# Layer-0 attention with scores made two steps at a time, caches loaded in four parts, and the first queries in the same program block

### What does this kernel compute?

```python
def diff_weights(q, k, lam, mask):
    s = jnp.einsum("bqhcd,bkhcd->bhcqk", q, k).astype(jnp.float32) * (HEAD_DIM ** -0.5)
    if mask is not None:
        s = jnp.where(mask, s, NEG_INF)
    p = jax.nn.softmax(s, axis=-1)
    return p[:, :, 0] - lam * p[:, :, 1]
...
        if l < N_A:
            hn = rmsnorm(h, g_attn[l])
            q, k, v = jnp.split(hn @ w_a_qkv[l], 3, axis=-1)
            q = rope(q.reshape(nb, ns, A_HEADS, 2, HEAD_DIM), pos)
            k = rope(k.reshape(nb, ns, A_HEADS, 2, HEAD_DIM), pos)
            ...
            if prompt:
                o = diff_attn_prompt(q, k, v, lam)
            else:
                k_all = jnp.concatenate(
                    [cache_a_k[l].reshape(nb, past, A_HEADS, 2, HEAD_DIM), k], axis=1)
                v_all = jnp.concatenate([cache_a_v[l], v], axis=1)
                o = diff_attn_full(q, k_all, v_all, lam)
            o = rmsnorm(o, a_subln[l]) * (1.0 - lam0)
            h = h + o.reshape(nb, ns, D_MODEL) @ w_a_o[l]
```

### What does the change do?

The core loop of TensorE in `phase_a0` makes the scores of two steps one behind the other, then values of one step, the projection matmuls of both steps, and values of the other step. GpSimd loads a unit's cached keys and values in four parts each, at steps 2, 8, 14 and 20 of the unit that uses them, where it loaded them whole at the start of a unit. `phase_q0` runs in the same program block as the phases behind it (its body is otherwise as before but for PSUM banks and some buffers' places), and the turning of its last two query tiles comes after the first projection matmuls of `phase_a0`.

```diff
+        def turn_queries(e, t):
+            pt = obank(t % 2).bitcast(BF16)
+            e.wait_ge(qrot_done.sem, t + 1)
+            if t >= 2:
+                e.wait_ge(b_done.sem, t - 1)
+            for kc in range(8):
+                ins = e.transpose(pt[:, kc * 128:(kc + 1) * 128], qr[t % 2][:, kc * 128:(kc + 1) * 128], ident[:])
+            ins.then_inc(*qt_done.up())
...
-                    for t in range(NT + 3):
-                        if t < NT:
-                            turn_rows(t)
-                        if 1 <= t <= NT:
-                            project(t - 1)
-                        if t >= 3:
-                            turn_queries(t - 3)
+                for t in range(NT + 1):
+                    if t < NT:
+                        turn_rows(t)
+                    if t >= 1:
+                        project(t - 1)
+                    if t >= 3:
+                        turn_queries(e, t - 3)
...
-                def load_cache(u):
-                    if u:
+                def load_cache(u, x):
+
+                    if u and x == 0:
                         e.wait_ge(pv_done.sem, pv_done.at(A0_NS * u))
-                    e.dma_start(out=CK[:], in_=cakt_d[u]).then_inc(*ck_in[0].up())
-                    e.dma_start(out=CV[:], in_=cavx_d[u]).then_inc(*cv_in[0].up())
+                    e.dma_start(out=CK[:, x, :], in_=cakt_d[u][:, x, :]).then_inc(*ck_in[0].up())
+                    e.dma_start(out=CV[:, x, :, :], in_=cavx_d[u][:, x, :, :]).then_inc(*cv_in[0].up())
...
-                    if g == 2:
-                        load_cache(0)
-                    for f in A0_DONE[g - 1]:
-                        if f % 9 == 8 and f // 9 + 1 < 8:
-                            load_cache(f // 9 + 1)
+                    if 0 <= g < A0_G and g % A0_NS in (2, 8, 14, 20):
+                        load_cache(g // A0_NS, g % A0_NS // 6)
...
                 for g in range(-5, 0):
                     fill(g)
+                    if g < -3:
+
+                        turn_queries(e, g + 20)
+                e.wait_ge(qprod_done.sem, qprod_done.at(0))
+                e.wait_ge(b_done.sem, b_done.at(0))
                 scores(0)
                 scores(1)
-                for g in range(A0_G):
+
+                for g in range(0, A0_G, 2):
                     if g + 2 < A0_G:
                         scores(g + 2)
+                        scores(g + 3)
+                    values(g)
                     fill(g)
-                    values(g)
+                    fill(g + 1)
+                    values(g + 1)
...
-        phase_q0(load_w0, grow0, xn0, junk0, Wq, tcq, tsq, qr, lamb, lamt)
         with nc.Block() as block:
+            phase_q0(block, load_w0, grow0, xn0, junk0, Wq, tcq, tsq, qr, lamb, lamt)
             phase_a0(block, load_w0, KT0, Vx, PT, W0, CK0, CV0, OC, SQ, ON0, TC, TS, KST0, VST0, K16, Wo0)
```

More of the change, by code:

```diff
@@ L320, in pool_load_w @@
                 e.dma_start(out=dst[:, i * 2:(i + 1) * 2, :], in_=v[:, i * 2:(i + 1) * 2, :]).then_inc(*into.up())
-        def phase_q0(load_w, grow, xn, junk, Wq, tcq, tsq, qr, lamb, lamt):
-            r4 = "p (g c f) -> p g c f"
[L327 to L393, removed]
-                        if t < NT:
[L395 to L414, removed]
-                        if 1 <= t <= NT:
[L416 to L430, removed]
-                        for kc in range(8):
[L432 to L441, removed]
-                            for kc in range(8):
-                                ins = e.matmul(PS_S[t % 2][:, nh, :], A[:, kc, t * 128:(t + 1) * 128],
-                                               Wq[:, kc, nh * 512:(nh + 1) * 512], start=(kc == 0), stop=(kc == 7))
-                        ins.then_inc(*q_done.up())
-                    def turn_queries(t):
-                        pt = obank(2 + t % 2).bitcast(BF16)
-                        e.wait_ge(qrot_done.sem, qrot_done.at(t + 1))
-                        if t >= 2:
-                            e.wait_ge(b_done.sem, b_done.at(t - 1))
-                        for kc in range(8):
-                            ins = e.transpose(pt[:, kc * 128:(kc + 1) * 128], qr[t % 2][:, kc * 128:(kc + 1) * 128], ident[:])
-                        ins.then_inc(*qt_done.up())
-                    e.wait_ge(ident_in.sem, ident_in.at(1))
-                    for t in range(NT + 3):
-                        if t < NT:
-                            turn_rows(t)
-                        if 1 <= t <= NT:
-                            project(t - 1)
-                        if t >= 3:
-                            turn_queries(t - 3)
@@ new lines, in turn_queries, with phase_q0, _, load_x @@
+        def turn_queries(e, t):
[6 more added lines that the diff above has]
+            ins.then_inc(*qt_done.up())
+        def phase_q0(block, load_w, grow, xn, junk, Wq, tcq, tsq, qr, lamb, lamt):
+            r4 = "p (g c f) -> p g c f"
+            @block.sync
+            def _(e):
+                def load_x(t):
+                    e.dma_start(out=h[:, t, :], in_=x_d[t * 128:(t + 1) * 128, :]).then_inc(*x_in[t].up())
+                e.dma_start(out=lamb[:], in_=alam_d.partition_broadcast(128)).then_inc(*lamb_in.up())
+                load_x(0)
+                e.dma_start(out=grow[:], in_=g_attn_d[0].partition_broadcast(128)).then_inc(*grow_in.up())
+                load_x(1)
+                e.dma_start(out=cs[:], in_=cs_d).then_inc(*cs_in.up())
+                for t in range(2, NT):
+                    if t == 5:
+                        e.wait_ge(w_in[0].sem, w_in[0].at(4))
+                    load_x(t)
+                e.dma_start(out=gsubr[:], in_=asub_d.partition_broadcast(128)).then_inc(*gsub_in.up())
+            @block.gpsimd
+            def _(e):
+                e.dma_start(out=ident[:], in_=ident_d).then_inc(*ident_in.up())
+                pool_load_w(e, Wq, wqkv_d[:, 0:D], w_in[0])
+                e.dma_start(out=mkl[:], in_=mkl_d).then_inc(*pat_in.up())
+                e.dma_start(out=mkr[:], in_=mkr_d).then_inc(*pat_in.up())
+                e.wait_ge(w_in[0].sem, w_in[0].at(4))
+                load_w(e, 0)
+                load_w(e, 1)
+                for t in range(NT):
+                    tc, ts, dst = [x[t % 2][:].rearrange(r4, c=2, f=32) for x in (tcq, tsq, qr)]
+                    e.wait_ge(qprod_done.sem, qprod_done.at(2 * t + 2))
+                    if t >= 2:
+                        e.wait_ge(qt_done.sem, qt_done.at(t - 1))
+                    e.tensor_tensor(dst[:, :, 0, :], tc[:, :, 0, :], ts[:, :, 1, :], ALU.subtract)
+                    e.tensor_tensor(dst[:, :, 1, :], tc[:, :, 1, :], ts[:, :, 0, :], ALU.add).then_inc(*qrot_done.up())
+            @block.vector
+            def _(e):
+                def norm(t):
+                    dve_reciprocal(e, t)
+                    if t == 0:
+                        e.wait_ge(grow_in.sem, grow_in.at(1))
+                    if t >= 2:
+                        e.wait_ge(xt_done.sem, xt_done.at(t - 1))
+                    e.wait_ge(rstd_done.sem, rstd_done.at(t + 1))
+                    e.scalar_tensor_tensor(xn[t % 2][:], h[:, t, :], rstd[:, t:t + 1], grow[:], ALU.mult, ALU.mult).then_inc(*xn_done.up())
+                def products(t):
+                    cosb = cs[:, t, 0:32].unsqueeze(1).unsqueeze(1).broadcast_to([128, 16, 2, 32])
+                    sinb = cs[:, t, 32:64].unsqueeze(1).unsqueeze(1).broadcast_to([128, 16, 2, 32])
+                    src = PS_S[t % 2][:].rearrange("p a (g c f) -> p (a g) c f", c=2, f=32)
+                    e.wait_ge(q_done.sem, q_done.at(t + 1))
+                    if t >= 2:
+                        e.wait_ge(qrot_done.sem, qrot_done.at(t - 1))
+                    e.tensor_tensor(tcq[t % 2][:].rearrange(r4, c=2, f=32), src, cosb, ALU.mult).then_inc(*qprod_done.up())
+                    e.tensor_tensor(tsq[t % 2][:].rearrange(r4, c=2, f=32), src, sinb, ALU.mult).then_inc(*qprod_done.up())
+                e.memset(eps[:], EPS).then_inc(*eps_set.up())
+                e.wait_ge(lamb_in.sem, lamb_in.at(1))
+                e.tensor_tensor(lamt[:, 0:64], lamb[:, 0:64], lamb[:, 64:128], ALU.mult).then_inc(*lam_step.up())
+                e.tensor_tensor(lamt[:, 64:128], lamb[:, 128:192], lamb[:, 192:256], ALU.mult).then_inc(*lam_step.up())
+                e.wait_ge(lam_step.sem, lam_step.at(2))
+                e.reduce_sum(lams[:, 0:1], lamt[:, 0:64], AX.X).then_inc(*lam_step.up())
+                e.reduce_sum(lams[:, 1:2], lamt[:, 64:128], AX.X).then_inc(*lam_step.up())
+                e.wait_ge(lam_exp.sem, lam_exp.at(1))
+                e.tensor_tensor(neglam[:], lams[:, 3:4], lams[:, 2:3], ALU.subtract).then_inc(*lam_step.up())
+                e.wait_ge(lam_step.sem, lam_step.at(5))
+                e.tensor_scalar(neglam[:], neglam[:], -LAM0, 1.0, ALU.add, ALU.mult)
+                for t in range(NT + 2):
+                    if t < NT:
+                        norm(t)
```

(74 more changed lines are left out.)

### What does the profiler show before the change?

How to read it: one execution, slowest core, us unless ns; L and a number is a source line. 1 busy time by engine, 2 the same in 40 slices (tenths; PEclk the granted TensorE clock), 3 DMA queues, 4 the chain that set the end, 5 groups by cost and what they waited for, 6 DMA issues and landing times.

```text
span 2018.5 us, 44139 instructions; the slowest of 8 cores (2004.0 to 2018.5 us)
## 1 busy us (share of the span) xinstructions
PE 1872.0 (93%) x15840; PEld 1043.9 (52%) x15840; DVE 783.3 (39%) x1598; ACT 850.1 (42%) x1267; POOL 690.6 (34%) x975
## 2 busy tenths in 40 slices
PE   3978889999989999999999988999999999999998
PEld 1556656666654444444444445666644444444443
DVE  3954444554446312121113445566654111211134
ACT  2646666666773311112123435666744112111233
POOL 3654444454441432425233401111103324243321
PEclk9989899999999999999999999999989999999999
DMA  9325656654568440504114673465575505022012
GB/s 207 63 45 96 108 99 111 112 101 84 101 130 135 79 78 1 84 1 61 28 47 70 80 103 59 81 97 88 107 124 100 83 1 84 1 35 50 1 73 105
DMA packets 243539, 157.05 MB, mean 78 GB/s; under 512 B 169728, under 2 KB 213248, under 8 KB 241152
## 3 DMA queue, kind: packets, MB, share of 16 engines
q0 software_dynamic: 61104, 75.83, 25.3%
q1 hardware_dynamic: 182224, 78.40, 17.6%
HBM read 166.82 MB, written 31.98 MB: 98 GB/s over the span
## 4 chain that ended last, share of the span: by engine, by line
PE 75%; DMA 7%; DVE 3%; ACT 3%; issue 3%; POOL 1%; SPq 1%; DVEq 0%; ACTq 0%; POOLq 0%
PE pss L1362 23%; PE pso L1344 23%; PE pss L1196 6%; PE pso L802 5%; PE pso L733 4%; PE pss L762 4%; PE pso L1070 3%; DMA av<-VST 3%; PE pso L1063 3%; DMA A<-xn 2%; PE pss L1117 2%; ACT PT L714 2%; ACT PT L1015 1%; PE pso L1149 1%; DMA KT<-K 1%
## 5 line engine op out<-in xcount | busy, mean ns | idle before, releaser
L1260 POOL TENSOR_TENSOR H<-RL 128x512 bf16<-128x512 f32 (+1 forms) x320 | 291.5, 913 | 613.2 <-ACT RL L1283 610.8
L1324 DVE TENSOR_TENSOR h<-pss,h 128x1024 f32<-128x1024 f32 x136 | 166.6, 1225 | 723.9 <-PE pss L1362 723.9
L1283 ACT ACTIVATE RL<-pso 128x512 f32<-128x512 f32 (+1 forms) x320 | 170.0, 533 | 639.0 <-PE pso L1344 622.9
L714 ACT ACTIVATE PT<-pss 128x1024 bf16<-128x1024 f32 (+2 forms) x312 | 287.4, 968 | 48.3 <-PE pss L762 27.7
L1344 PE MATMUL pso<-A,W1b 128*128 128x512 bf16 (+1 forms) x1280 | 238.9, 347 | 3.5 <-ACT RL L1283 3.5
L1344 PE MATMUL pso<-A,W1a 128*128 128x512 bf16 (+1 forms) x1280 | 238.2, 347 | 4.2 <-DVE h L1204 4.2
L1362 PE MATMUL pss<-W2a,H 128*128 128x512 bf16 x1088 | 238.1, 379 | 0.0
L1362 PE MATMUL pss<-W2b,H 128*128 128x512 bf16 x1088 | 237.8, 379 | 0.0
L802 PE MATMUL pso<-Vx,PT 128*128 128x129 bf16 x2176 | 181.0, 227 | 19.6 <-ACT OC L706 19.5
L733 PE MATMUL pso<-W,A 128*128 128x256 bf16 x1088 | 177.9, 285 | 15.3 <-DVE VST L649 13.2
L1015 ACT ACTIVATE PT<-pss 128x768 bf16<-128x768 f32 (+2 forms) x184 | 154.7, 865 | 72.8 <-DVE pss L944 27.6
(11 more groups left out here) (142 smaller groups left out, 2100.3 us busy)
## 6 DMA issues: line engine op xcount, KB each, us to landing
h<-x SPq DMA_DIRECT2D x17, 512.0 KB, 14.3
y<-ys SPq DMA_DIRECT2D x17, 512.0 KB, 2.6
CV<-cavx POOLq DMA_DIRECT2D x8, 1032.0 KB, 16.5
ak<-KST SPq DMA_DIRECT2D x64, 128.0 KB, 2.3
av<-VST SPq DMA_DIRECT2D x64, 128.0 KB, 2.8
CK<-cakt POOLq DMA_DIRECT2D x8, 1024.0 KB, 11.1
W1a<-w_ff POOLq DMA_DIRECT2D x16, 512.0 KB, 11.9
W2a<-w_ff POOLq DMA_DIRECT2D x16, 512.0 KB, 16.0
```

The costliest lines, as they stand in the source:

```text
L714: e.activation(out=PT[g % 3][:, :, 0:n], in_=PS_S[g % 2][:, :, 0:n], func=AF.Exp, scale=0.125).then_inc(*exp_done.up())
L1260: e.tensor_tensor(H1[i % 2][:, fc, 0:n], RL[fc % 2][:, 0:n], RL[fc % 2][:, 0:n], ALU.mult).then_inc(*h1_done.up())
L1283: e.activation(out=RL[fc % 2][:, 0:n], in_=obank(fc % 4)[:, 0:n], func=AF.Relu).then_inc(*relu_done.up())
L1324: e.tensor_tensor(h[:, t, :], PS_S[t % 2][:].rearrange("p a n -> p (a n)"), h[:, t, :], ALU.add).then_inc(*h_done.up())
```

### How long did it take before?

| what | before |
|---|---|
| median of 3 runs | 2022.09 us (2021.11 to 2026.51) |
| the profiled execution | 2020.06 us |
| its span, slowest core / all cores | 2018.5 us / 2004.0 to 2018.5 us |
| PE / DVE / ACT / POOL busy | 93% / 39% / 42% / 34% of the span |
| granted TensorE clock, mean over the span | 0.978 |
| PE busy from 100 to 600 us, where layer-0 attention lies | 438 of 500 us |

### What was expected?

TensorE's order of work was taken to set the pace in layer-0 attention, ScalarE's exponentials close behind. Costs of 60 us less gains of 33 us and 12 us clock and slack gave 15 us slower; forecast 2034 us, range 2000 to 2058.

### What happened to the run time?

The edit cost 1.1% of the run time.

| kernel | median | ratio to the kernel before |
|---|---|---|
| before | 2024.3 us | |
| changed | 2048.11 us (2042.49 to 2049.53, 4 runs) | 1.011, 95% interval 1.0083 to 1.0136 |

The change makes the kernel 1.1% slower, some 22 to 24 us.

The account below looks back on a forecast made before the run.

Parts of the forecast that it names:

- The main cause: Layer-0 attention, block ends: second scores stand before projection and values, waiting for ScalarE's exponential behind the copy; costs 60 us together.
- The size at odd ends: Blocks ending on an odd step: second scores wait about 1.6 us, counted as 1.2 us lost at 36 ends.
- The size at even ends: Blocks ending on an even step: second scores wait for one exponential more, about 0.5 us at 36 ends.
- What pairing saves: TensorE in layer-0 attention: 0.1 to 0.24 us saved per pair on roughly 84 of 156 without a block's end, 15 us.
- The caches: Cache loads in quarters no longer hold up the stores of V, a 13.2 us wait: 12 us gained, and some clock.
- The joined block: Start of attention: the first 60 projection matmuls, 8.4 us, can run while the last queries are turned; 6 us gained.
- The term without a source: Whole sum: a further 12 us taken off the cost for some clock and slack.
- The rival: Block ends: fills behind the copy mostly absorb its wait, only the 33 us gains count, about 1990 us; faster given 0.30.

### Why was the prediction right, and where its sum was off?

The forecast was 2034 us, 12 us slower than before, with 2000 to 2058 us as its range; its own sum said 15 us. Measured were 2048.11 us, 1.1% slower, some 22 to 24 us. The direction and the cause were right. The size came near in part by luck: several terms were off, in both directions.

- **The main cause.** The second scores of a pair stand ahead of all of the pair's values and projection matmuls. At a block's end on an odd step, the exponential that they wait for stands on ScalarE behind the copy of the finished sums, and the copy waits for the values just made. The first and second scores there start 1.88 us apart with TensorE idle for 1.49 us of it; in the kernel before, the same 1.88 us held projection and values. Putting the copy behind the second exponential, and nothing else, cut the waits behind these ends from 60.1 to 4.9 us and brought the kernel from 1.011 to 0.993 of the time before (2048.11 to 2008.53 us). The old loop in the changed kernel, with the rest left as it is, took 2000.66 us, 0.990 of before. So the pairing costs about 2% there, and the copy's place on ScalarE accounts for most of it.
- **The size at odd ends.** The prediction read a wait of about 1.6 us and counted 1.2 us of it as lost at 36 ends, 43 us. The usual wait was 1.49 us, some were up to 5.63 us, and with the waits of the kernel before taken off, 54 us were lost. Taking off 0.4 us of the wait had no row behind it.
- **The size at even ends.** Where a block ends on an even step, the prediction counted 0.5 us at 36 ends, 18 us, for one exponential more. The second scores there waited mostly 0.52 us, the first a little longer than before; together they waited 21.5 us, 16 us more than before. This term was right.
- **What it left out.** While TensorE waits more for exponentials, it waits less elsewhere: the wait of values for the copied sums fell from 19.5 to 9.3 us, and to 10.2 us with the new loop alone. No term stood for this gain.
- **What pairing saves.** The prediction counted 15 us from fewer changes between the two kinds of matmul, on the pairs without a block's end. With the new loop alone, TensorE's waits grew by 49 us and the span by 34 us, so 15 us were saved. In stretches at the full granted clock a pair that waited for nothing took 0.21 us less (median), and a pair with a wait still 0.07 us less; each kind gave about half, so the sum was right, and not where it comes from. In the trace eight score matmuls in a row hold TensorE for 0.54 us, where four held it for 0.32 us: 0.10 us less for one change fewer. The Trainium skill, TensorEngine Tiling (Array Packing), section Key Properties, says that changing the tiling mode drains TensorE; the trace agrees, with about 0.1 us at such a change.
- **The caches.** Loading them in four parts was counted at 12 us; alone it gave 14 us (ratio 0.993), because TensorE's 13.2 us of waiting on V's copies and 10.0 us on turned keys went. But this gain does not simply add to the others: with the new loop alone and whole caches, the wait on V's copies had all but gone too, and only some 6 us of waits for keys (median of the cores) were left for the caches to remove.
- **The joined block.** Running the first queries in the same program block was counted at 6 us; the first scores came 5.1 us sooner, at 127.95 us against 133.03 us. It was not run alone; with the old loop, the joined block and the caches in parts the kernel took 2000.66 us, with the caches in parts alone 2008.07 us, which fits but is not clear of noise.
- **The term without a source.** The costs were put at 60 us and the gains at 33 us, and a further 12 us were then taken off for "some clock and slack", which no row carried. The granted clock did rise, from 0.94 to 0.96 between 140 and 580 us on the slowest core, and over layer-0 attention from 0.955 to 0.964 (median of the cores). By estimate that is worth at most 4 us of the 411 us that TensorE works there. The 27 us without that term lie closer to the 22 to 24 us measured, but only because the errors above largely cancel.
- **The rival.** The strongest way to a faster kernel was that the projection matmuls behind the scores would absorb the copy's wait. They cannot: they stand behind the second scores in TensorE's order, and TensorE waited 86.9 us for exponentials, against 11.3 us before.

### What carries over to other kernels?

Before two pieces of work are put one behind the other on the engine that sets the pace, follow what the second one waits for through the other engine's own order: anything that stands ahead of its releaser there, and itself waits for the first engine, becomes idle time. Moving that item one place later in the other engine's program gave back some 36 us without touching the paced engine, though here the old order on the paced engine was still some 8 us faster. Price such a wait from the interval that the trace already shows (here 1.88 us from scores to scores), ask what work filled it before and whether that work can still run there, take nothing off a sum for slack that no row shows, and do not add the gains of two changes that remove waits on the same engine before asking whether they remove the same wait.

### What was not expected?

With the caches in parts the median store of V landed later, 4.6 us against 3.0 us, and yet the kernel was 14 us faster: the longest landing fell from 18.5 to 11.1 us. VectorE's longest wait for these stores fell from 9.8 to 4.1 us, its waits together only from 48.6 to 33.4 us, and TensorE's wait behind them, 13.2 us, went. So it was the few long stores, not the typical one, that reached TensorE.
